# GpSimd builds attention's padded query matrices and mask tile during the delta chain

**Trace summary.** How to read it: one execution, slowest core, us unless ns; L and a number is a source line. 1 busy time by engine, 2 the same in 40 slices (tenths; PEclk the granted TensorE clock), 3 DMA queues, 4 the chain that set the end, 5 groups by cost and what they waited for, 6 DMA issues and landing times.

```text
span 711.4 us, 12312 instructions; the slowest of 8 cores (699.3 to 711.4 us)
## 1 busy us (share of the span) xinstructions
PE 628.5 (88%) x4249; PEld 576.8 (81%) x4249; DVE 390.1 (55%) x618; ACT 229.3 (32%) x499; POOL 120.9 (17%) x77
## 2 busy tenths in 40 slices
PE   2789895887989987987898999969898989999998
PEld 1578794776889987987888999835588989999998
DVE  0784599776554699963345333254645156666300
ACT  2534645442555504123443221122341122222100
POOL 0343122457453223330000001000000000000000
PEclk9989999797999998999999999968999888888989
DMA  7700030011112311689931223930004857787781
GB/s 212 177 30 31 30 104 30 0 61 63 60 60 77 103 49 45 157 213 249 319 138 60 91 89 99 330 141 0 1 1 137 283 186 244 254 261 260 229 266 52
DMA packets 49462, 92.39 MB, mean 130 GB/s; under 512 B 19773, under 2 KB 29549, under 8 KB 48890
## 3 DMA queue, kind: packets, MB, share of 16 engines
q1 hardware_dynamic: 43178, 86.09, 38.8%
q10 hardware_dynamic: 5904, 4.47, 1.9%
q0 software_dynamic: 320, 1.05, 0.5%
HBM read 81.71 MB, written 9.89 MB: 129 GB/s over the span
## 4 chain that ended last, share of the span: by engine, by line
PE 57%; DVE 21%; issue 8%; ACT 7%; DMA 5%; SPq 2%; POOL 1%; DVEq 0%; ACTq 0%; POOLq 0%
PE banks L268 29%; DVE px_acc L945 4%; DVE px_sq L951 2%; PE banks L274 2%; PE banks L275 2%; PE banks L276 2%; PE banks L1643 2%; DVE hx L922 2%; DVE px_term L1029 2%; DMA inverses<-px_mblk 1%; DMA xT<-in_xT 1%; PE banks L1314 1%; DVE px_acc L943 1%; PE banks L1270 1%; PE banks L1621 1%
## 5 line engine op out<-in xcount | busy, mean ns | idle before, releaser
L274 PE MATMUL banks<-k_hH,px_hi 128*128 128x344 f32 x384 | 131.3, 342 | 0.9 <-POOL px_lo L664 0.9
L275 PE MATMUL banks<-k_hL,px_hi 128*128 128x344 f32 x384 | 124.4, 324 | 0.0
L276 PE MATMUL banks<-k_hH,px_lo 128*128 128x344 f32 x384 | 124.2, 324 | 0.0
L268 PE MATMUL banks<-ff_hf,ring 128*128 128x134 f32 x704 | 92.6, 302 | 2.3 <-DVE ff_hf L2016 2.3
L268 PEld LDWEIGHTS banks<-ff_hf,ring 128*128 128x128 f32 x704 | 92.4, 213 | 2.4 <-issue 2.4
L274 PEld LDWEIGHTS banks<-k_hH,px_hi 128*128 128x128 f32 x384 | 74.5, 194 | 3.5 <-issue 2.7
L275 PEld LDWEIGHTS banks<-k_hL,px_hi 128*128 128x128 f32 x384 | 74.0, 193 | 2.5 <-issue 1.7
L276 PEld LDWEIGHTS banks<-k_hH,px_lo 128*128 128x128 f32 x384 | 73.7, 192 | 0.0
L268 PE MATMUL banks<-k_hw,ring 128*128 128x134 f32 (+1 forms) x448 | 58.9, 289 | 4.0 <-ACT mr_rawq L1333 4.0
L664 POOL TENSOR_TENSOR px_lo<-k_raw_w,px_hi 128x1024 fp32r<-128x1024 f32 x16 | 46.1, 2879 | 82.5 <-ACT px_hi L748 82.3
L268 PEld LDWEIGHTS banks<-k_hw,ring 128*128 128x128 f32 x448 | 56.4, 199 | 4.5 <-issue 4.3
(11 more groups left out here) (328 smaller groups left out, 1013.3 us busy)
## 6 DMA issues: line engine op xcount, KB each, us to landing
ring<-in_w_win SPq DMA_DIRECT2D x88, 512.0 KB, 5.0
k_raw_w<-in_w_pre SPq DMA_DIRECT2D x17, 512.0 KB, 3.5
ring<-in_w_down SPq DMA_DIRECT2D x16, 512.0 KB, 4.8
xT<-in_xT SPq DMA_DIRECT2D x3, 1376.0 KB, 14.1
ring<-in_w_down SPq DMA_DIRECT2D x8, 384.0 KB, 3.9
keys<-px_kst SPq DMA_DIRECT2D x4, 516.0 KB, 3.6
at_kT<-keys SPq DMA_DIRECT2D x1, 2064.0 KB, 10.9
m_rows<-px_m ACTq DMA_DIRECT2D x8, 256.0 KB, 2.2
```

The costliest lines, as they stand in the source:

```text
L268: ins = pe.matmul(out, k.ring[r][:, c * P:c * P + P], act(a), start=first and n == 0, stop=last and n == len(chunks) - 1)
L274: pe.matmul(out, w[0], a[0], start=start, stop=False)
L275: pe.matmul(out, w[0], a[1], start=False, stop=False)
L276: return pe.matmul(out, w[1], a[0], start=False, stop=stop)
```

**Starting point.**

| | before |
|---|---|
| median of 3 runs | 713.67 us |
| the profiled execution's own time | 712.97 us |
| span of its slowest core (core 0) | 711.4 us |
| spans of the 8 cores | 699.3 to 711.4 us |
| TensorE busy, of the span | 628.5 us (88%) |
| VectorE busy | 390.1 us (55%) |
| ScalarE busy | 229.3 us (32%) |
| GpSimd busy | 120.9 us (17%) |
| mean granted TensorE clock, core 0 | 0.926 |

**Task.**

```python
def block(args):
    q1b, q2b, qp = args
    rel = qp[:, None] - k_pos[None, :]
    bias = jnp.moveaxis(rel_bias[t5_bucket(rel)], -1, 0).astype(jnp.float32)
    visible = rel >= 0

    def probs(qx, kx):
        s = jnp.einsum('bqhd,bkhd->bhqk', qx, kx).astype(jnp.float32) * scale + bias
        return jax.nn.softmax(jnp.where(visible, s, NEG_INF), axis=-1)

    p = probs(q1b, k1) - lam * probs(q2b, k2)
    return jnp.einsum('bhqk,bkhv->bqhv', p.astype(v.dtype), v)
...
o_a = rmsnorm(o_a.astype(x.dtype), onorm_a) * jax.nn.silu(z_a.reshape(b, t, H_A, DV_A))
...
mixed = jax.nn.sigmoid(g_a) * (o_a @ w_branch[0]) + jax.nn.sigmoid(g_b) * (o_b @ w_branch[1])
x = x + mixed @ w_o
```

**Change tried.** GpSimd, not VectorE, clears and fills the query matrices and the mask tile, at points within the mixer stage; the tiles move to SBUF places that nothing reads at that time. The list of GpSimd's work in the mixer stage now interleaves these with its two cache gathers: the sample matrix `qs` and half 0 of `qz` early, half 1 and `qh` behind the key gather, the mask tile when the last prompt tile's `v` product has read its matrices and the mask has landed, and then the value gather. TensorE waits for all ten query steps and all three mask steps before `hs`. VectorE's attention part begins with the two small sign vectors and `outputs`. The mask's landing place is one row of another tile.

```diff
--- before.py
+++ after.py
@@ -1105,8 +1105,11 @@
     k.m_xs = sb.at[0]
     first = k.area("at", k.m_free, M0 - PT * W * 4)
     bias, hbias, sbias = first("bias", [P, H, NEAR]), first("hbias", [NHALO, NEAR]), first("sbias", [NSAMP, NK])
-    mask, v_new = first("mask", [1, SEQ]), first("v_new", [QN, W])
+    v_new = first("v_new", [QN, W])
     FIRST_TILES = -(-(first.at[0] - k.m_free) // (W * 4))
+    mask = k.put("at_mask", [P, SEQ], first.at[0] - W * 4)[P // 4:P // 4 + 1, :]
+    first.at[0] += SEQ * 4 - W * 4
+    mask_r, ones_r = first("mask_r", [P, SEQ], F32R), first("ones_r", [P, P], F32R)
     kT, v = k.put("at_kT", [P, H, TP], M0), k.put("at_v", [P, PT, W], M0 - PT * W * 4)
     xs = sb("xs", [P, W])
     kbg, kd, wT = ([sb(f"{n}{u}", [P, W]) for u in range(2)] for n in ("kbg", "kd", "wT"))
@@ -1121,7 +1124,12 @@
     accq = sb("accq", [P, H, HWN + TA - 1])
     a7 = k.put("mx_a7", [P, H, OWN], sb.at[0] - 2240)
     vc = k.put("at_vc", [P, PAGES, W], k.m_hw)
+    qh = k.put("at_qh", [P, H * (P + 2 * HALO)], sb.at[0])
+    qs = k.put("at_qs", [P, H * (P + 2 * QN)], k.m_xs + 7 * W * 4)
+    qz = [k.put(f"at_qz{m}", [P, H * OWN], at) for m, at in enumerate((k.m_sig - H * WN * 4, k.m_sig + PAGES * W * 4))]
+    k.at_made = qh, qs, qz, mask_r, ones_r
     k.at_loaded = kT, v, v_new, kc, vc, bias, hbias, sbias, mask
+    k.at_set = [k.sem(f"at_{n}_set") for n in ("q", "mask")]
     k.at_in = [k.sem(f"at_{n}_in") for n in ("k", "v", "bias", "mask", "kc", "vc")]
     qT, qgT = (sb(n, [P, H, WN]) for n in ("qT", "qgT"))
     sq, rb = (sb(n, [P, H * WN]) for n in ("sq", "rb"))
@@ -1188,7 +1196,37 @@
         pool.memset(U[:, :, :], 0.0).then_inc(cleared[1], 1)
         pool.wait_ge(*k.small_made)
         pool.memset(S[:, :, :], 0.0).then_inc(S_zero, 1)
-        load_cache(k, pool, (a_ready, 3), k.block_done[N_WIN - 1])
+        q_set, mask_set = k.at_set
+        half = lambda m: slice(64 * m, 64 * m + 64)
+        read = lambda s, part=0: (done[use[s][part][0]], use[s][part][1] + 1)
+
+        query, masked = Links(pool, q_set), Links(pool, mask_set)
+
+        def spread_queries(m):
+            query(pool.memset(qz[m][half(1 - m), :], 0.0))
+            query(pool.tensor_copy(hd(qz[m][half(m), :]), k.qTb[half(m), :, HALO:HALO + OWN]))
+
+        query(pool.memset(qs[:, :], 0.0))
+        pool.wait_ge(qb_ready, 1)
+        for m in range(2):
+            query(pool.tensor_copy(hd(qs[half(m), :])[:, :, m * QN:(m + 1) * QN], k.qTb[half(m), :, HALO + OWN:WN]))
+        pool.wait_ge(spread[1], P // BLK)
+        spread_queries(0)
+        pool.wait_ge(*read("qk", 1))
+        pool.wait_ge(a_ready, 3)
+        load_cache(k, pool, k.at_loaded[3], "cache_kT", k.at_in[4])
+        pool.wait_ge(k.at_in[4], 16 * PAGES)
+        spread_queries(1)
+        query(pool.memset(qh[:, :], 0.0))
+        for m in range(2):
+            query(pool.tensor_copy(hd(qh[half(m), :])[:, :, m * HALO:(m + 1) * HALO], k.qTb[half(m), :, 0:HALO]))
+        pool.wait_ge(*read(f"v{PT - 1}"))
+        masked(pool.memset(mask_r[:, :].bitcast(F32), 0.0))
+        masked(pool.tensor_copy(ones_r[:, :], k.c("ones")))
+        pool.wait_ge(k.at_in[3], 16)
+        masked(pool.tensor_copy(mask_r[0:1, :], mask))
+        pool.wait_ge(*k.block_done[N_WIN - 1])
+        load_cache(k, pool, vc, "cache_v", k.at_in[5])
 
     @block.tensor
     def _(pe):
@@ -1492,7 +1530,7 @@
 
     sp.wait_ge(*v_read)
     sp.wait_ge(*k.bias_stored)
-    sp.dma_start(mask[:, :], d["pad_mask"]).then_inc(mask_in, 16)
+    sp.dma_start(mask, d["pad_mask"]).then_inc(mask_in, 16)
 
     with k.nc.allow_non_contiguous_dma(reason="skewed reads"):
         skew = lambda h, q0, key0, n, cols: bass.AP(k.bias_dram.tensor, h * P * ML + key0 - q0 - MLO, [[ML - 1, n], [1, cols]])
@@ -1509,15 +1547,11 @@
     sp.dma_start(v[:, :, :], k.v_dram[:, 0:PT, :]).then_inc(v_in, 16)
 
 
-def load_cache(k, pool, q_read, hw_read):
-
-    kc, vc = k.at_loaded[3:5]
-    kc_in, vc_in = k.at_in[4:6]
-    for buf, src, arrived, read in ((kc, "cache_kT", kc_in, q_read), (vc, "cache_v", vc_in, hw_read)):
-        pool.wait_ge(*read)
-        for g in range(PAGES):
-            rows = bass.IndirectOffsetOnAxis(ap=k.cache_rows[:, g:g + 1], axis=0)
-            pool.indirect_dma_start(buf[:, g, :], None, k.d[src], rows).then_inc(arrived, 16)
+def load_cache(k, pool, buf, src, arrived):
+
+    for g in range(PAGES):
+        rows = bass.IndirectOffsetOnAxis(ap=k.cache_rows[:, g:g + 1], axis=0)
+        pool.indirect_dma_start(buf[:, g, :], None, k.d[src], rows).then_inc(arrived, 16)
 
 
 def attention_steps():
@@ -1542,14 +1576,14 @@
     sem = lambda n: k.sem(f"at_{n}")
     done, free = k.bank_done, k.bank_free
     k_in, v_in, bias_in, mask_in, kc_in, vc_in = k.at_in
-    (q_set, mask_set, chain, maxed, exped, weighed, edge_weighed, edge_ready, moved, halo_set,
+    q_set, mask_set = k.at_set
+    (at_begun, chain, maxed, exped, weighed, edge_weighed, edge_ready, moved, halo_set,
      pv_done, sq_ready, ob_done) = (sem(n) for n in (
-         "q_set", "mask_set", "chain", "max", "exp", "weighed", "edge_weighed", "edge", "moved",
+         "begun", "chain", "max", "exp", "weighed", "edge_weighed", "edge", "moved",
          "halo_set", "pv", "sq", "ob"))
     sb = k.area("at", k.m_x, k.m_free)
     kT, v, v_new, kc, vc, bias, hbias, sbias, mask = k.at_loaded
-    mask_r, ones_r = sb("mask_r", [P, SEQ], F32R), sb("ones_r", [P, P], F32R)
-    qh = sb("qh", [P, H * (P + 2 * HALO)])
+    qh, qs, qz, mask_r, ones_r = k.at_made
     E = [sb(f"e{m}", [P, SEQ]) for m in range(2)]
     pr = sb("pr", [P, SEQ])
     eh, es = sb("eh", [NHALO, HK]), sb("es", [NSAMP, NK])
@@ -1563,8 +1597,6 @@
     sT, sTq = sb("sT", [P, PAGES, H, QN]), sb("sTq", [QN, H, QN])
     behind = k.area("at2", k.m_xs, M_END)
     sq, rb, oraw = (behind(n, [P, H * WN]) for n in ("sq", "rb", "oraw"))
-    qz = [behind(f"qz{m}", [P, H * OWN]) for m in range(2)]
-    qs = behind("qs", [P, H * (P + 2 * QN)])
     wide = [k.banks[:, 2 * m:2 * m + 2, :].rearrange("p a n -> p (a n)") for m in range(2)]
     pt, po = ([k.bank(b + m) for m in range(2)] for b in (4, 6))
     ident = k.c("ident")
@@ -1587,7 +1619,7 @@
     @block.gpsimd
     def _(pool):
 
-        pool.wait_ge(q_set, 2)
+        pool.wait_ge(at_begun, 1)
         for u in range(2):
 
             pool.memset(prT[u][:, PT - 1, 0:HALO], 0.0).then_inc(halo_set, 1)
@@ -1611,10 +1643,10 @@
 
         for s in order:
             if s == "hs":
-                pe.wait_ge(q_set, 6)
+                pe.wait_ge(q_set, 10)
                 pe.wait_ge(k_in, 16)
                 pe.wait_ge(bias_in, 16 * 5 * H)
-                pe.wait_ge(mask_set, 2)
+                pe.wait_ge(mask_set, 3)
                 for c0, c1 in ((0, 512), (512, HK)):
                     out = wide[0][:, c0:c1]
                     for h in range(H):
@@ -1636,8 +1668,6 @@
             elif s[:2] == "sc":
                 h, m = int(s[2]), int(s[3])
                 dn = take(s)
-                if s == "sc00":
-                    pe.wait_ge(q_set, 10)
                 for c0 in (0, 512):
                     out = wide[m][:, c0:c0 + 512]
                     pe.matmul(out, qz[m][:, h * OWN:h * OWN + OWN], kT[:, h, c0:c0 + 512], start=True, stop=False)
@@ -1736,25 +1766,10 @@
     def _(dve):
         link = Links(dve, chain)
 
-        dve.memset(qh[:, :], 0.0).then_inc(q_set, 1)
-        dve.memset(qs[:, :], 0.0).then_inc(q_set, 1)
-        dve.wait_ge(q_set, 2)
-        for m in range(2):
-            r = slice(64 * m, 64 * m + 64)
-            dve.tensor_copy(hd(qh[r, :])[:, :, m * HALO:(m + 1) * HALO], k.qTb[r, :, 0:HALO]).then_inc(q_set, 1)
-            dve.tensor_copy(hd(qs[r, :])[:, :, m * QN:(m + 1) * QN], k.qTb[r, :, HALO + OWN:WN]).then_inc(q_set, 1)
-        for m in range(2):
-            r = slice(64 * m, 64 * m + 64)
-            dve.memset(qz[m][64 - 64 * m:128 - 64 * m, :], 0.0).then_inc(q_set, 1)
-            dve.tensor_copy(hd(qz[m][r, :]), k.qTb[r, :, HALO:HALO + OWN]).then_inc(q_set, 1)
-        link(dve.memset(mask_r[:, :].bitcast(F32), 0.0))
-        dve.tensor_copy(ones_r[:, :], k.c("ones")).then_inc(mask_set, 1)
-        dve.wait_ge(mask_in, 16)
-        dve.tensor_copy(mask_r[0:1, :], mask[:, :]).then_inc(mask_set, 1)
-
         for sg, name in ((sgh, "halo_map"), (sgs, "samp_map")):
             link(dve.scalar_tensor_tensor(sg[:, :], k.c(name)[:, 1:2], -1.0, k.lam[:, :], ALU.mult, ALU.mult))
             link(dve.tensor_tensor(sg[:, :], sg[:, :], k.c(name)[:, 0:1], ALU.add))
+        dve.sem_inc(at_begun, 1)
         k.outputs(dve)
 
         def maximum(r, src, c):
```

**Effect.** New time over old: 0.9923, so faster.

The changed kernel takes 706.3 us (median of 14 runs, 703.73 to 721.01), against 711.99 us for the kernel before in the same comparison; the ratio is 0.9923 with a 95% interval of 0.9902 to 0.9944. That is 5.5 us, between 4.0 and 7.0, off 712. In the profiled executions of the first two experiments some cores ran at a lower clock than the others, so from those two only durations are taken that agree on all eight cores.

The account below looks back on a forecast made before the run. VectorE was taken to bound the boundary between delta chain and attention, building query matrices and mask while TensorE idled. 713.67 less 5.25 (idle time) and 0.6 (clock) gave 707.8 us, range 705.0 to 710.8.

Parts of the forecast that it names:

- main term: Delta chain to attention: TensorE starts the halo scores right behind the norm product, at about 470.9 instead of 476.15 us; 5.25 us gone.
- no transfer held the scores: Same boundary: the needed transfers have landed, with DMA share down to 0.04 from 468 to 471 us; no gain of its own.
- the prediction's second condition: Ahead of the first maximum: VectorE must not become the next wait; its reciprocal starts 5.2 us earlier and ends in time.
- GpSimd's idle time: Before the boundary: GpSimd does nothing but two gathers, so its new steps are ready well ahead of 470 us.
- The term that missed: the clock: From the halo scores on: without the hole TensorE's clock rises earlier relative to them; 0.6 us counted, 1.3 us possible.
- forecast sum of 5.85 us: Whole kernel: 5.25 us of TensorE's idle time plus 0.6 us from the clock, expected to reach the end.
- The slower side: Delta chain: GpSimd's new steps, about 10 us, slow VectorE and ScalarE, giving about 717 us; slower by over 1%: 0.03.

Follow-up runs that it names:

- the first two experiments: Against the changed kernel, only the mask tile, then only the query matrices, stayed on GpSimd, the rest back on VectorE: 0.9986 and 0.9935 of before.
- the last three experiments: Changed kernel with VectorE's old list as dead work (0.9992 of before), with VectorE making the tiles within the chain (0.9959), with GpSimd's new steps four times (0.9912).

**Why the prediction was right, and where one term missed.**

**Main cause.** The gain comes from 5.46 us by which TensorE's halo scores waited for VectorE. Between the sample's last state step and these scores VectorE cleared and filled the query matrices and the mask tile, and it started its own next work, the delta branch's output, only behind them. From state step to scores it took 6.63 us before and 1.17 us after, the same on all eight cores. The prediction named 5.25 us of TensorE's idle time behind the norm product as its main term. The boundary shrank by 5.46 us, as the scores now start 0.2 us before the profile's end of the norm product (469.54 against 469.74 us on core 3), where they started behind it. The first weights of the scores are now loaded at 469.10 us, while the norm product runs; before, they were loaded at 476.12 us, 0.03 us ahead of the first score product. The Trainium skill says on its page "TensorE: Matmul & The Clock Gate", section "Step-by-step: what each phase is for", that weight loads can be pulled ahead of products still under way; by that rule, this trace agrees. The first of these loads before the change, on core 0:

```profile
476.12 0.50 PEld L1621 LDWEIGHTS banks<-at_kT,at_qh 128*128 128x128 f32 x2 [5.99 <-issue]
```

The prediction also said that no transfer held the scores, and read this from a DMA share of 0.04 between 468 and 471 us. In the rest of the hole, from 471 to 474 us, the share was 0.50, so that row alone does not carry it. The runs do: with the tiles made early the scores start 1.17 us behind the state step on every core.

**The whole list counts, not only its last item.** The profile put the wait down to the mask copy. With only the mask moved to GpSimd, the scores still started 4.84 us behind the state step and the time was 0.9986 of before (0.9959 to 1.0013); with only the query matrices moved it was 2.91 us and 0.9935 (0.9901 to 0.9969). The two savings, 1.79 and 3.72 us, add up to the 5.46 us within 0.05.

**VectorE's release, the prediction's second condition.** It said that VectorE must not become the next wait and that its reciprocal would start as much earlier as TensorE. That held: it ended the delta branch's output 12.74 us behind the state step before and 7.39 us after, and waited 3.58 us on core 3 for the first maximum, where it had waited 3.54 us on core 0 before. How much hangs on it was seen when VectorE went through the same steps as dead work while TensorE didn't wait for them. TensorE's scores started 1.17 us behind the state step, but from there to the maximum it took 3.6 us more than with the change, TensorE idled 5.17 us further on (1.55 with the change), and the time was 0.9992 of before (0.9970 to 1.0013). That dead list was 1.8 us longer than the old one. Allowing for this, an estimate is that TensorE's early start alone is worth about half of the 5.0 us; the whole gain needs both engines to be released.

**The place in time, not the engine, sets the boundary.** The prediction argued with GpSimd's idle time. When VectorE itself did all steps, in its wait ahead of the last state step, the boundary shrank to the same 1.17 us, and the way to the end of attention's output to 65.30 us, against 65.43. The time was 0.9959 of before (0.9928 to 0.9990): a gain, but a smaller one than the 0.9923 of the change, and the runs do not show whether the rest is noise or a cost elsewhere.

**The term that missed: the clock.** The prediction added 0.6 us, possibly 1.3, since TensorE's clock should come back earlier relative to the halo scores once the hole was gone. It didn't. From the start of the scores to the first maximum it was 9.67 us before and 9.64 us after. The clock was at the lower level (0.50) from before the norm product on in both traces. It came back 2.8 to 6.0 us after the scores began before the change, in the mean of the cores 4.4 us, and 3.0 to 5.1 us, in the mean 4.5 us, after it. In addition attention behind the first maximum took 54.62 us instead of 54.11. In the execution before, three of the eight cores went through the scores of the first heads at full clock; after the change, none did. These three took 53.0 us for that stretch; the other five took 54.8 us before, and all eight 54.6 us after. The windows of core 1 before, as one of those three, and of core 3 after, both behind the first maximum (the granted clock is the third number from the end):

```profile
484.00:488.00 4.00, 2.34 (x21) 2.28 (x20) 2.08 (x8) 2.72 (x4) 0.00 (x0) 1.00 0.00 0
488.00:502.00 14.00, 12.87 (x50) 7.01 (x48) 8.97 (x21) 2.96 (x7) 0.33 (x2) 1.00 0.01 2
```

```profile
484.00:487.00 3.00, 3.00 (x7) 1.53 (x6) 0.94 (x4) 0.00 (x0) 0.00 (x0) 0.59 0.01 3
488.00:498.00 10.00, 9.96 (x40) 5.59 (x39) 6.41 (x15) 2.41 (x4) 0.33 (x2) 1.00 0.01 2
```

So the clock gave back 0.5 us in this pair of executions rather than add 0.6. From the start of the scores to the end of attention's output it was 63.79 us before and 64.26 after. It was 64.13 us where VectorE made the tiles within the chain, and 63.83 us with GpSimd's steps repeated: a small loss or nothing, and no gain. From state step to the end of attention's output the net is 4.99 us, or 0.70% of 712; the measured 0.77% (0.56 to 0.98) holds it. The forecast sum of 5.85 us lies within that interval too, but its clock term is not what filled it, and that the sum came so close is in part luck. The forecast time of 707.8 us was counted from the 713.67 us of three runs, while the kernel before took 711.99 us over the 14 of the comparison. That difference of 1.7 us is as large as the distance of 1.5 us to the measured 706.3 us; as ratios, 0.992 was forecast and 0.9923 measured.

**The slower side.** The prediction's way to a slower time was that GpSimd's new steps, which it put at 10 us without a working, would slow the chain. They took 6.4 us, and in the changed kernel the state multiplies on VectorE kept their 0.69 us, as none of the new steps ran beside one. With every new step done four times, one multiply grew to 0.97 us on all eight cores and another to 1.53 us on four, beside copies of GpSimd, and even then the time was 0.9912 of before (0.9882 to 0.9942). The mechanism is real and small. The Trainium skill describes it on its page "SBUF — State Buffer", section "Who interferes with whom": a VectorE instruction with two SBUF inputs contends with a GpSimd instruction that reads SBUF. By that rule the stretched multiply is of the right kind, and this trace agrees: the add behind it, which reads one input from PSUM, ran beside the same copies and kept its 0.69 us. Clears are not free either: four clears of GpSimd in a row stretched a VectorE copy of one SBUF tile into another from 0.68 to 1.03 us.

**The chain and the feed-forward layer** came out 1.06 and 2.10 us longer in the one profiled execution after. Their spread from core to core is larger than that, and the comparison over 14 runs shows a gain as large as the boundary's, so nothing is built on them. What made them longer in that execution stays open.

**What to carry to other kernels.**

When a stage begins with set-up work on the engine whose result the next stage also waits for, sum the whole serial list between the last true dependency and the first product, not only the step that the profile names as releaser. Then look for a wait of any engine, the same one included, that is long enough to take the list in earlier, and for SBUF that nobody reads then. Check that every engine on the path ahead is released, not only the one that idles: starting TensorE 5.5 us earlier while VectorE went through a list 1.8 us longer than the old one was worth 0.7 us, and by the estimate above about half of the 5.0 us with a list of the old length.

**What the runs showed of the hardware that was not expected.**

- After the change TensorE ran at clock 0.50 from 462 to 466 us on core 3 with 4.00 of 4.00 us busy in the small products of the sample's tile, and stayed at 0.50 through the norm product (3.45 of 4.00 us busy from 466 to 470 us). A closed hole did not bring the clock back earlier relative to the scores.
- Copies of one row on GpSimd (1 partition, 1024 elements, 1.03 us each), four in a row, stretched a 128x512 multiply on VectorE from 0.69 to 1.53 us when they met, and one of the copies took 1.31 us. Clears of 128x544 on GpSimd stretched a 32x1024 copy on VectorE from 0.68 to 1.03 us.
- The stretch behind attention, with the same instructions, took 168.6 and 170.7 us in the mean of the cores on one chip, and 154.4 to 155.2 us in the profiles of the last three experiments, on two other chips. The granted clock differs with it: 0.87 and 0.89 in two windows of 80 us on core 0 before, and 0.98 and 1.00 in windows of 80 and 70 us on core 4 with the four repeats:

```profile
540.00:620.00 80.00, 77.04 (x590) 76.90 (x591) 41.07 (x136) 15.95 (x83) 0.00 (x0) 0.87 0.73 238
620.00:700.00 80.00, 80.00 (x634) 80.00 (x634) 33.08 (x113) 13.23 (x81) 0.00 (x0) 0.89 0.76 241
```

```profile
540.00:620.00 80.00, 77.74 (x663) 77.57 (x662) 43.18 (x145) 17.76 (x101) 0.00 (x0) 0.98 0.82 273
620.00:690.00 70.00, 68.90 (x602) 68.70 (x600) 28.47 (x102) 9.40 (x64) 0.00 (x0) 1.00 0.69 231
```
